# Another interleaving of the pieces on all five engines, and the last output tile in two halves

## The edit

The words in the five lists of `RUN` are interleaved in another way; every kind keeps its count and its inner order. The start and the end of PE's list, and the end of DVE's:

```diff
             "PE": """
-                norm*2 ts*2 sig ts*2 sig ts*3 kk sig ts kk ts*3 sig ts s_norm ts*2 kk s_tok*2 u kk s_tok u amat s_tok norm tr norm band ts*2 neu s_tok u x neu s_tr ts neu s_pool u sig ts sig neu ts
+                norm*2 ts*2 sig ts*3 sig ts*2 kk*2 sig ts*4 sig s_norm ts*3 kk u s_tok*2 kk s_tok*2 u amat s_tok norm*2 tr band ts*2 u s_tr neu x u s_pool neu ts neu sig ts*2 neu sig neu s_lora sig
...
-                dn*2 up*7 dn*3 up dn up*6 dn*4
+                dns dn*3 up*8 dn*2 up*2 dn up dn up*5 dn*3 up ups up dn up*4 dn ups dn*2 up*2 dn up dns up*5 dn*3 up dn up*4 dns up xs up*2 dn up*2 dn up dn up dn up*6 dn*4 up*6 dn*4
             "DVE": """
...
-                up*6 ups up*2 dn*2 dns up ups dn up*4 dn up*3 dn*3 up*2 dn dns up w0 up*5 y dn xs dn up y up*2 y dn*2 up*5 y dn y dn y up y dn up dn up*2 y*3 up*4 y dn y*2 dn y*2 dn*2 y*2
+                ups dn up*2 dn ups up dn up*5 dns dn w0 y dn*2 up*3 dn up*2 y dns up*3 dn y xs dn*2 up*2 dn y up*6 y dn*2 y*2 up dn y dn up*2 y up y up*3 y up y*2 dn*2 y dn y dn y*2
```

```diff
# SyncE, piece y
+                    if i == NTILE:
+                        sp.wait_ge(*DVE_YL.at(0, "y0"))
+                        sp.dma_start(out=y_d[t * 128:(t + 1) * 128, 0:512], in_=X1[t][:, 0:512]).then_inc(d_y.sem, 16)
+                        sp.wait_ge(*DVE_Y.at(i, "y"))
+                        sp.dma_start(out=y_d[t * 128:(t + 1) * 128, 512:], in_=X1[t][:, 512:]).then_inc(d_y.sem, 16)
+                        continue
# VectorE, piece y
+                    if i == NTILE:
+                        dve.scalar_tensor_tensor(out=xa[:, 0:512], in0=xa[:, 0:512], scalar=yrs[:, t:t + 1], in1=GF[:, 0:512], op0=ALU.mult, op1=ALU.mult)._wait_ge(*ACT_Y.at(i, "ex")).then_inc(DVE_YL.sem, 1)
+                        dve.scalar_tensor_tensor(out=xa[:, 512:], in0=xa[:, 512:], scalar=yrs[:, t:t + 1], in1=GF[:, 512:], op0=ALU.mult, op1=ALU.mult).then_inc(DVE_Y.sem, 1)
+                        continue
# ScalarE, piece y
+                    if i == NTILE:
+                        act.activation(out=xb16[i % 2][:, 0:512], in_=X1[t][:, 0:512], func=AF.Square, scale=1.0 / 32, accum_out=rsd[:, 0:1])._wait_ge(*DVE_DN.at(((NFB - 1) * NTILE + t) * 2, "x")).then_inc(ACT_YL.sem, 1)
+                        act.activation(out=yrs[:, t:t + 1], in_=rsd[:, 0:1], func=AF.Identity, bias=epsc[:, 2:3])._wait_ge(*ACT_YL.at(0, "h0")).then_inc(ACT_YL.sem, 1)
+                        act.activation(out=xb16[i % 2][:, 512:], in_=X1[t][:, 512:], func=AF.Square, scale=1.0 / 32, accum_out=yssq[:, t:t + 1])._wait_ge(*added).then_inc(ACT_Y.sem, 1)
+                        act.wait_ge(*ACT_YL.at(0, "e0"))
+                        act.activation(out=yrs[:, t:t + 1], in_=yssq[:, t:t + 1], func=AF.Ln, bias=yrs[:, t:t + 1])._wait_ge(*ACT_Y.at(i, "sq")).then_inc(ACT_Y.sem, 1)
```

More of the change, by code:

```diff
@@ L429, in build_program @@
         PE_DN = steps("pe_dn", ["p"]); DVE_DN = steps("dve_dn", ["x"])
-        ACT_Y = steps("act_y", ["sq", "ln", "ex"]); DVE_Y = steps("dve_y", ["y"])
+        ACT_Y = steps("act_y", ["sq", "ln", "ex"]); DVE_Y = steps("dve_y", ["y"]); ACT_YL = steps("act_yl", ["h0", "e0"]); DVE_YL = steps("dve_yl", ["y0"])
         PE_UPS = steps("pe_ups", ["p"]); ACT_UPS = steps("act_ups", ["rl"]); DVE_UPS = steps("dve_ups", ["sq"])
@@ L463, in build_program @@
+                s_st2*2 norm out u norm u out norm out u*2 s_gn out*2 plt norm u*2 s_st2 norm w0*2 out xl w0 xl*2 w0 xl w0*4 xl w0 xl w0 xl*3 w0*3 out w0 out w0 lw xl out lw out xl*2 lw*2 xl*2 lw*5
+                fin w0 xl lw xl lw*16 gf lw*22 y*17
             """,
             "PE": """
-                norm*2 ts*2 sig ts*2 sig ts*3 kk sig ts kk ts*3 sig ts s_norm ts*2 kk s_tok*2 u kk s_tok u amat s_tok norm tr norm band ts*2 neu s_tok u x neu s_tr ts neu s_pool u sig ts sig neu ts
-                neu s_lora sig ts neu kk sa tr ts*2 sig ts m amat kk ts*2 x neu sa mixp neu ts m kk ts neu ts norm x gbn band neu gvar norm u kk neu u gbn ts amat mixp neu*2 sa tr band ts m neu sig
@@ L476, in build_program @@
-                up*2 dn up dn*2 up*5 dn*2 up*4 dn*2 up*5 dn*2 up dn up*2 dn up*4 dn up dn*3 up*7 dns dn*3 up*2 ups dn up*3 ups up*3 dn*2 dns dn up*2 dn up*6 dn up dn dns dn*2 up*6 xs up dn up dn up
-                dn*2 up*7 dn*3 up dn up*6 dn*4
+                norm*2 ts*2 sig ts*3 sig ts*2 kk*2 sig ts*4 sig s_norm ts*3 kk u s_tok*2 kk s_tok*2 u amat s_tok norm*2 tr band ts*2 u s_tr neu x u s_pool neu ts neu sig ts*2 neu sig neu s_lora sig
+                neu ts tr kk ts*3 sig sa m amat kk ts neu x ts mixp sa neu ts neu kk ts m gbn ts neu norm band x gvar norm u kk neu u gbn ts amat mixp neu*2 tr sa band ts gfin neu m sig x ts sa neu
@@ new lines, in build_program @@
+                sig ts neu sig out neu kk ts m ts neu sig ts*2 x amat kk sa neu gvar tr mixp ts*3 neu m neu ts x kk gfin ts neu sa out m kk ts neu x norm*2 neu gvar u gbn u amat sa ts neu ts gbn tr m
+                ts neu ts x neu sig gfin sig sa neu m sig*2 neu gvar ts out neu kk ts x ts sa band amat kk ts*2 m ts neu ts x neu ts neu gbn ts neu sa kk gfin neu out neu m ts s_pmix tr mixp norm gvar
+                norm x kk u sa u amat ts*2 neu m gbn tr ts*2 neu sig x band gfin neu sig sa out kk m ts neu sig ts*2 neu sig ts gvar neu x amat ts neu kk ts sa tr neu m gbn ts*3 x neu mixp sa gfin neu
@@ new lines, in build_program @@
+                kk out ts m norm*2 gvar kk ts neu ts u ts neu x amat ts sig neu sa sig u sig tr sig m band neu x gfin sa neu m gbn out neu gvar ts*3 neu x kk neu ts amat kk neu sa ts*2 neu ts*2 m x
+                ts*2 kk sa gfin m mixp neu out kk norm neu gbn norm gvar neu ts*2 u tr ts neu x amat sa sig m neu tr x sig gfin u gbn sa neu m band neu ts neu sig*2 neu out kk ts*2 gvar ts*2 neu x ts
+                tr sa kk ts*3 m ts x amat neu kk sa gfin neu ts neu m kk neu norm out u neu norm gvar amat x neu mixp ts sa neu ts u tr m ts sig neu x ts gbn sig neu sig sa s_yT gbn sig m gfin kk neu
@@ new lines, in build_program @@
+                out ts*3 neu band tr gvar ts*3 neu kk x amat sa ts*4 neu*2 m plt kk neu x gfin sa kk neu out m neu*2 gvar mixp amat x neu gbn gfin s_out sa neu m neu gbn x out neu sa h2 neu gbn tr m
+                tr h2 gvar amat neu h2 neu x gfin neu sa h2 m out x neu sa up*2 neu h2 m neu up x neu h2 gvar up sa gbn h2 up m up x h2 sa gfin up m ups gvar h2 out up gfin up*2 out dn*2 h2 dn up h2*2
+                dn up*2 h2 up*2 h2 fin up*3 dn*3 h2 dn up*2 dns up*3 h2 ups up h2 dn*2 up dn up dn up*6 dn up dn*2 up*2 dn up*5 dn*2 up*3 dn*2 up*7 dn up dn*3 up*6 dn*4 up*9 dn*2 up dn up*2 dn up*5 dn
@@ L491, in build_program @@
[L491 to L492 removed]
+                wi wl norm*2 wi ts wi lora ts wi wl ts*2 cum ts*2 wi ts pre cum neu wi ts wi pre ts*3 wi s_norm ts wi ts*2 cum*2 wo pre*2 amat norm wo norm ts wo tr lora ts s_tr s_z s_pool neu*2 ts*2
@@ new lines, in build_program @@
+                cum neu ts neu*2 ts wo neu tr wo cum pre ts s_bh ts m ts amat s_kk ts*2 wo cum neu pre s_st1 neu ts gbn m ts*2 norm cum neu norm pre neu pre gbn amat neu ts gvar tr s_st2 neu*2 lora m
+                ts gfin wo neu ts wo ts cum s_st1 neu out neu pre ts*2 cum m neu ts amat ts neu pre tr gvar s_st2 ts neu ts m neu cum ts*2 gfin pre cum ts neu out m neu ts norm*2 pre neu gbn s_st1
+                amat gvar ts*2 tr m gbn neu*2 lora ts*2 neu gfin neu s_st2 m neu gvar ts cum out neu cum neu ts pre ts amat s_st1 m ts cum ts pre ts neu ts neu gbn ts*2 neu gfin neu s_st2 neu out cum
@@ new lines, in build_program @@
+                ts tr s_pmix m norm neu pre norm pre amat gvar ts lora m ts s_st1 tr gbn ts*2 neu cum gfin s_st2 out neu pre ts neu m ts*2 cum neu ts neu amat neu gvar ts cum tr pre ts m gbn neu ts*3
+                neu gfin cum s_st1 neu out ts norm*2 pre m ts neu pre lora ts neu amat ts*2 s_st2 gvar neu cum tr m neu gfin neu gbn s_st1 out s_st2 neu m ts neu ts*2 neu gvar neu amat ts cum pre ts
+                pre m ts neu ts*2 cum rs ts*2 gfin neu pre cum out norm gbn neu norm pre m neu ts gvar lora ts tr neu amat m ts tr gfin gbn neu cum m neu s_st1 neu*2 ts s_st2 out cum neu ts*2 pre ts
@@ new lines, in build_program @@
+                neu gvar ts tr neu ts pre ts m ts cum amat ts*2 gfin neu pre ts neu cum neu norm pre m out neu norm amat neu s_gn gvar neu ts*2 lora tr m ts cum neu ts gbn s_yT gbn neu gfin out m ts
+                neu ts*2 neu tr cum rs pre ts*2 neu ts amat cum ts neu pre ts gvar ts*2 neu m plt cum neu gfin w0 neu pre out w0 neu pre m neu amat neu w0 gvar gbn gfin w0 neu m s_out w0 gbn neu out
+                neu h2 w0 neu tr gbn m tr w0 h2 amat neu gvar w0*2 neu h2 gfin m neu h2 neu out neu*2 h2 m up w0 h2 w0 neu gbn gvar up h2 up m up h2 up*2 gfin gvar h2 up out m ups up gfin dn out w0*2
@@ new lines, in build_program @@
+                cu*2 h2 dn*3 rs up h2 up*3 h2 cu h2 fin cu*2 up*3 cu up h2 dn h2 cu up dn*2 cu up rs up*2 w0 dn up*3 dns up dn h2*2 dn up dn*2 up*7 dn w0 dn up*3 cu dn*2 up*4 cu up dn cu dn cu*2 up*2
```

(32 more changed lines are left out.)

30 lines of the change are left out of this document (1 added, 29 removed).

## The computation

```python
def _rmsnorm(x, g):
    xf = x.astype(jnp.float32)
    y = xf * lax.rsqrt(jnp.mean(xf * xf, axis=-1, keepdims=True) + RMS_EPS)
    return (y * g.astype(jnp.float32)).astype(x.dtype)
...
    def step(S, inp):
        r_t, w_t, k_t, v_t, aa_t, bb_t = inp
        sa = jnp.einsum('bhvk,bhk->bhv', S, aa_t)
        S = S * w_t[:, :, None, :] + sa[..., None] * bb_t[:, :, None, :] + v_t[..., None] * k_t[:, :, None, :]
        return S, jnp.einsum('bhvk,bhk->bhv', S, r_t)
...
    h = _rmsnorm(x, norm1_g)
    proj = h @ w_in                      # (T, 1024) @ (1024, 2304)
    pool_out, new_pool = _pool_mixer(proj[..., :POOL_W], pool_buf, pos0, pool_w, pool_scale)
    rwkv_out, new_S, new_shift = _rwkv7_mixer(proj[..., POOL_W:], ...)
    mix = jnp.concatenate([pool_out, rwkv_out], axis=-1).astype(x.dtype) @ w_out
    x = x + mix.astype(x.dtype)
    h2 = _rmsnorm(x, norm2_g)
    x = x + (jnp.square(jax.nn.relu(h2 @ w_up)) @ w_down).astype(x.dtype)   # 1024 -> 4096 -> 1024
...
y_prompt = _rmsnorm(hp, norm_f_g)
```

## Where the time went without the edit

| what | value |
|---|---|
| median of three runs | 997.5 us |
| the profiled execution, its time and its span | 998.36 us, 996.8 us (slowest core; the cores lie between 988.5 and 996.8) |
| busy: PE, DVE, ACT, POOL | 908.6, 634.5, 542.9, 179.4 us |
| chain that ended last | PE 64%, DVE 12%, issue 8%, ACT 8%, DMA 7% |
| granted TensorE clock, mean of core 0 | 0.979 |
| PE's idle time before L772, for ACT rsd L1438 (before its first instruction) | 10.9 us |
| PE's idle time before L876, for DVE hT L1152 (its second wait) | 9.3 us |

### Profiler output for the unedited kernel

How to read it: one execution, slowest core, us unless ns; L and a number is a source line. 1 busy time by engine, 2 the same in 40 slices (tenths; PEclk the granted TensorE clock), 3 DMA queues, 4 the chain that set the end, 5 groups by cost and what they waited for, 6 DMA issues and landing times.

```text
span 996.8 us, 28729 instructions; the slowest of 8 cores (988.5 to 996.8 us)
## 1 busy us (share of the span) xinstructions
PE 908.6 (91%) x11747; PEld 534.6 (54%) x11824; DVE 634.5 (64%) x1306; ACT 542.9 (54%) x1102; POOL 179.4 (18%) x247
## 2 busy tenths in 40 slices
PE   1689898989999899998799999999999999999997
PEld 1446666566766666666564545444444445545443
DVE  2975999789989999889764454334324343333457
ACT  2668979678898878886566222311231111242345
POOL 0221535335253534233010000000000000000000
PEclk9869999999999999999999999999999999999999
DMA  9844132221133212024644852223133111110115
GB/s 256 251 158 115 50 108 66 66 90 41 42 111 108 66 45 87 6 76 135 222 153 155 254 193 67 85 64 106 56 95 104 48 38 46 62 43 1 64 66 210
DMA packets 38315, 99.94 MB, mean 100 GB/s; under 512 B 5372, under 2 KB 15514, under 8 KB 38170
## 3 DMA queue, kind: packets, MB, share of 16 engines
q1 hardware_dynamic: 38186, 98.11, 31.1%
HBM read 78.71 MB, written 19.85 MB: 99 GB/s over the span
## 4 chain that ended last, share of the span: by engine, by line
PE 64%; DVE 12%; issue 8%; ACT 8%; DMA 7%; SPq 1%; POOL 0%; DVEq 0%; ACTq 0%; POOLq 0%
PE ps L1095 21%; PE ps L1075 20%; PE ps L876 6%; PE ps L1056 3%; DMA stgm<-w_down 2%; PE ps L833 2%; DVE QB L1244 1%; DMA stgp<-g_lora_up 1%; PE ps L787 1%; PE ps L969 1%; PE ps L950 1%; PE ps L957 1%; DVE UB L1239 1%; DMA X<-x 1%; ACT L1485 1%
## 5 line engine op out<-in xcount | busy, mean ns | idle before, releaser
L1095 PE MATMUL ps<-WDN,actT 128*128 128x512 bf16 x998 | 225.2, 379 | 3.4 <-ACT WDN L1430 1.9
L1075 PE MATMUL ps<-H2T,WUP 128*128 128x512 bf16 x1001 | 226.5, 379 | 1.6 <-issue 0.5
L1532 ACT ACTIVATE rl<-ps 128x512 bf16<-128x512 f32 x128 | 74.8, 595 | 279.3 <-PE ps L1075 188.5
L1095 PEld LDWEIGHTS ps<-WDN,actT 128*128 128x128 bf16 x1024 | 99.7, 98 | 121.6 <-issue 2.4
L1075 PEld LDWEIGHTS ps<-H2T,WUP 128*128 128x128 bf16 x1024 | 99.3, 98 | 117.8 <-issue 0.3
L1299 DVE TENSOR_TENSOR actT<-rl 128x512 bf16<-128x512 bf16 x128 | 53.1, 426 | 169.7 <-PE ps L1095 107.9
L1313 DVE SCALAR_TENSOR_TENSOR X<-ps,rs,X 128x512 f32<-128x512 f32 x128 | 92.5, 747 | 84.7 <-PE ps L1095 84.7
L876 PE MATMUL ps<-hT,WIN 128*128 128x257 bf16 x896 | 122.4, 288 | 21.0 <-DVE hT L1152 9.3
L876 PEld LDWEIGHTS ps<-hT,WIN 128*128 128x128 bf16 x896 | 86.9, 102 | 44.1 <-issue 10.1
L1462 ACT ACTIVATE TMP<-ps,pder 128x256 f32<-128x256 f32 x112 | 52.8, 476 | 41.9 <-PE ps L876 41.2
L1244 DVE TENSOR_TENSOR QB<-ps,QB 128x512 bf16<-128x512 f32 x80 | 54.6, 683 | 13.5 <-PE ps L969 13.1
(11 more groups left out here) (261 smaller groups left out, 1626.0 us busy)
## 6 DMA issues: line engine op xcount, KB each, us to landing
stgm<-w_up SPq DMA_DIRECT2D x32, 512.0 KB, 4.0
stgm<-w_down SPq DMA_DIRECT2D x32, 512.0 KB, 4.1
stgw<-w_in SPq DMA_DIRECT2D x9, 1024.0 KB, 11.7
xin<-x SPq DMA_DIRECT2D x16, 512.0 KB, 5.7
xo<-x SPq DMA_DIRECT2D x16, 512.0 KB, 4.0
x<-xo SPq DMA_DIRECT2D x16, 512.0 KB, 5.0
X<-x SPq DMA_DIRECT2D x16, 512.0 KB, 5.7
y<-X SPq DMA_DIRECT2D x16, 512.0 KB, 2.7
```

Of the source, the lines that this page charges most:

```text
L1075: o = pe.matmul(pb[:, :], lhsT=WUP[fb % 2][:, c, fc * 128:(fc + 1) * 128], rhs=H2T[g][:, c, :], start=(c == 0), stop=(c == 7))
L1095: o = pe.matmul(pb[:, :], lhsT=actT[:, fc, k * 128:(k + 1) * 128], rhs=WDN[fb % 2][:, fc, dh * 512:(dh + 1) * 512], start=(fc == 0), stop= ...
L1532: act.activation(out=rl[o % 2][:, :], in_=PS[B.bank(p)][:, :], func=AF.Relu)._wait_ge(*PE_UP.at(o, "p")).then_inc(ACT_UP.sem, 1)
```

## A guess before measuring

The prediction took TensorE to bound the kernel, with only its idle time able to shrink. From 997.5 us it took 3 us for waits in the mixers and 1 us at the end: 993.5 us, range 987 to 999.

## Measured

The kernel now needs 1.3% more time.

| | us, device time | ratio to before |
|---|---|---|
| before | 997.45 median (996.58 to 1000.48) | |
| changed | 1011.6 median (1010.04 to 1078.34) | 1.0127 (95%: 1.0101 to 1.0152) |

The run at 1078.34 us was a disturbed one, with a low clock on one die, and is not in the ratio; all ratios here compare undisturbed runs. The change makes the kernel 1.27% slower, some 13 us; I had forecast 993.5 us.

What follows compares the result with a forecast made beforehand.

Steps and rivals of the forecast that it cites:

- The MLP has no idle time to give: In the MLP, TensorE was taken as busy 99.53 us of 100, so nearly no idle time could shrink there.
- The waits of the mixers shrink: In the mixers, waits between engines come to some 25 us; the new order was to win an eighth, 3 us.
- The two waits that I had named: In the mixers, TensorE's waits for VectorE's LW, 7.1 us in sum, and for ScalarE's z12b, 3.5 us.
- The pool: Waits between engines in the mixers that an order can move, counted at some 25 us in all.
- VectorE, 94% busy: In the mixers' best stretch VectorE is busy 94.34 of 100 us, so much of a filled wait returns as waiting for VectorE.
- The start is filled by transfers: Before the first projection, about 20 us idle are filled by input transfers; an order of pieces can hardly move that.
- The end gives 1 us: At the last tile, squaring the first half early and a half-length second store were to save 1 us together.
- the early square: At the last tile, squaring the first half early was to take about 0.5 us off the 1.06 us square.
- the shorter store: At the end, the second store is half as long, which may give another 0.5 us.
- The scaling in two pieces: Before the last store, the 1.28 us scaling done as two instructions was to give nothing.
- The way to a slower kernel: One piece too early costs 0.7 us in each of eight 256-token stretches: 1002 us; slower by over 0.5% had chance 0.07.

## Review

### Why the prediction was wrong

It said 993.5 us, and 1011.6 us were measured.

*The cause in short.* In the mixers the new order lets TensorE (PE) stand still where the old one kept it at work. With the two kernels compared weight load by weight load, so that equal work stands against equal work, PE lost 12.0 us more than in the kernel before (mean of the cores). It lost 5.1 of them in one stretch of 39 us, at 256 to 295 us, where the program of PE came too late; why is shown below. It lost 5.9 us after 351 us, mostly in waits for VectorE; where is shown, and why is not. Put into the kernel before, the new order cost 0.49% in that stretch (together with SyncE's new order), and 1.14% from 355 us on. These do not add up to the 1.27% of the whole, so the 13 us cannot be shared out exactly.

*The stretch at 256 to 295 us* is where two parts of the new order meet. SyncE sends three transfers of 512 KB within 1.3 us just before PE crosses from one block of 256 instructions into the next, and the next packet of PE's program starts 4.7 us after that crossing (1.7 us in the kernel before), the one after that 2.9 us after its own (1.0 us). In the same stretch PE's own new order puts the small matmuls of the chunks together, so that 256 instructions are used up in about 3 us when nothing stops them. PE stands still for 2.1 to 3.2 us in the middle of a piece on seven of eight cores. On seven cores the granted clock then falls to its lower level, 1.2 GHz: on core 5 from 284.5 to 291.4 us, where the stop ends at 285.9 us, which makes 0.93 of 2.4 GHz over 40 us. Put into the kernel before, the new order of the computing engines in this stretch alone took 1.0011 times as long as before, SyncE's new list alone 1.0003, and both together 1.0049 (1.0028 to 1.0069), with the stops back on seven cores. That is some 5 us. Taking it out of the changed kernel gave back less: with the old order on the four computing engines in this stretch PE lost 1.5 us there in place of 5.1, and the ratio fell only from 1.0127 to 1.0103 (1.0078 to 1.0128).

*The second half of the mixers* costs more by itself. With the old order up to 355 us and the new one behind, the kernel took 1.0114 times as long as before (1.0090 to 1.0139). Over the same loads, from 351 us on, PE's waits for VectorE are 13.3 us in the changed kernel and 14.9 us in that one, against 7.3 us before. Three tiles that VectorE writes make the difference: QB (the powers for the chunk inverse), mixT (the mixers' gated output) and T (a product for its norm), with 9.3 us of waits in the changed kernel and 2.9 us before. The low clock is no more than a small part: over these loads the clock was at 1.2 GHz for 9.0 us in the changed kernel, 10.7 us in the one with the old order first, and 8.1 us before (mean of the cores). Which exchange of pieces makes these waits was not tried, nor whether SyncE's order has a part in them, nor why the halves cost 1.15% and 1.14% alone and 1.27% together.

Step by step:

- *The MLP has no idle time to give.* Right: 99.45 us busy of 100, and PE loses 0.3 us more in all of it.
- *The waits of the mixers shrink; an eighth of 25 us, 3 us, is won.* This is the step that failed. The two waits that I had named did shrink, LW from 7.1 to 5.6 us and z12b from 3.5 to 3.4. But I took the waits of one order as a pool from which another order can only draw. The new order has waits of its own, and PE lost 12 us more than before: stops of 3.3 us and a half clock of 1.5 us in one stretch, and waits for VectorE of 13.3 in place of 7.3 us after 351 us. The list of waits before says what this order waits for and nothing of what another will. The pool was counted low besides: PE's waits for other engines on core 0 sum to some 40 us, without the 20 us at the start, so an eighth would have been 5 us.
- *VectorE, 94% busy, gives much of a filled wait back as a wait for itself.* Right, and stronger than I used it. With three projection pieces of the changed kernel moved back on PE alone, PE's stops fell from 3.6 to 0.8 us, and the stretch lost 4.0 us all the same, 2.3 us of it on core 5 in one wait for VectorE.
- *The start is filled by transfers, and an order hardly moves it.* It did not move it: +0.1 us up to 125 us. That transfers could also hold up PE's program later on I did not think of, though "issue" stood in the chain with 8%.
- *The end gives 1 us, half by the early square, half by the shorter store.* Half right: 0.49 us in all. The square gave 0.43 us as counted. The scaling in two pieces took 0.13 us longer, and of the 0.5 us for the shorter store about 0.2 us came.
- *The way to a slower kernel: 0.7 us in each of eight stretches, 1002 us.* The direction was there, at a chance of 0.07, and waits for VectorE are part of what came. The loss is not even, though: one stretch of 39 us has 5.1 us, and others have next to none; and the stops for PE's program were not in it.

### What to carry to other kernels

An order of pieces is a joint thing: the list of one engine cannot be priced without those of the others, the transfer queue included. The new order of the computing engines in one stretch and the new order of SyncE cost next to nothing alone (1.0011 and 1.0003) and half a per cent together. Moving three of PE's pieces back in the changed kernel, with all other engines left as they were, gave nothing back (1.0145 against 1.0127). When a trace shows an engine standing in the middle of a piece for "issue", look at the distance between such places and at what the transfer engines carried just before. Where an engine is about to run hundreds of small instructions in a few microseconds, look for large transfers that start just before; moving such transfers away by themselves, one by one, was not tried. And compare more than one trace of the kernel before: what one trace shows as a gain or loss of 1 us in a stretch can be the trace's own.

### What the runs showed of the hardware

The program itself travels by the same transfer engines as the data, in packets of 16 KB, and can be held up for 4.8 us while data take 91.2% of them. SyncE's new order alone, put into the kernel before, made the packet start 4.3 us after PE crossed a block boundary, against 1.7 us. That the packet stands behind the data's packets in the engine that carries it was not measured by itself. A late packet does no harm while PE has work in its present block: in the kernel before one started 3.2 us after the crossing (mean of the cores), and six cores went on without a stop, as the block took them 5.5 to 5.6 us. The two where it was later still (3.8 and 4.9 us) stopped for 0.7 and 1.5 us. At blocks of about 3 us in the changed kernel 2.5 us were enough for a stop. Where PE stood waiting for a packet at the two boundaries at 275 to 286 us, it went on 2.2 to 2.7 us after the packet had started, and the packet that it waited for had started only after the crossing of the boundary before. So PE behaves here as if it had the block it works on and the next, and no more. The Trainium skill, page "Runtime: NRT & Kernel Launch", section "Instruction fetch mechanics", gives PE room for 2048 instructions, and in a note of the same section speaks of only two blocks of 16 KiB; PE's stops at these boundaries agree with the note and not with the 2048, and the measurement decides.

A stop of 2 to 3 us is often followed by the lower clock, and not always. In the changed kernel seven cores had it and one (core 2, with a stop of 2.1 us) did not; with the two parts put together in the kernel before, seven cores stopped for 1.3 to 3.2 us and three had it. The granted clock of core 5 over 282 to 292 us in the changed kernel was 0.66:

```profile
282.00:292.00 10.00, 7.18 (x121) 5.35 (x117) 4.65 (x11) 5.02 (x11) 4.64 (x7) 0.66 0.17 55
```

Half clock cost another 1.5 us (mean of the cores) beside 3.3 us of stops there, so that a late packet can cost nearly half as much again as the stop that one sees.
